# A hybrid transformer step on one core: the sums of squares behind seven attention heads, by rounded matmuls of high and low parts

**Profiler page.** One profiled execution on the slowest core, in us unless ns is written; L12 is line 12 of the kernel. 1 busy time (PEld: TensorE's weight loads), 2 busy tenths in 40 slices (PEclk: granted clock), 3 DMA queues, 4 the chain that ended last, 5 costly groups with the idle time before them and its releaser, 6 DMA issues.

```text
span 1775.3 us, 30237 instructions
## 1 busy us (share of the span) xinstructions
PE 1708.9 (96%) x11464; PEld 1603.3 (90%) x11464; DVE 1085.2 (61%) x1760; ACT 705.4 (40%) x1148; POOL 638.5 (36%) x317
## 2 busy tenths in 40 slices
PE   6999999899999999999999999999999999999996
PEld 4888888598989999889998899998999999999996
DVE  2677677757866515667367653635878871377824
ACT  4455555536332212232246454544363331133324
POOL 4222112256433332333554212123745333333344
PEclk8999999999999999999999999999999999999998
DMA  9312222521454213543211111111202222122221
GB/s 361 125 54 70 68 63 67 207 82 49 164 192 166 92 63 119 188 180 123 78 66 54 49 53 55 60 48 42 95 25 71 74 86 77 60 83 71 84 82 59
DMA packets 58024, 168.97 MB, mean 95 GB/s; under 512 B 7744, under 2 KB 19520, under 8 KB 57920
## 3 DMA queue, kind: packets, MB, share of 16 engines
q1 hardware_dynamic: 51584, 163.33, 27.0%
q10 hardware_dynamic: 6336, 4.20, 0.8%
HBM read 159.10 MB, written 4.72 MB: 92 GB/s over the span
## 4 chain that ended last, share of the span: by engine, by line
PE 69%; DVE 9%; ACT 6%; DVEq 5%; issue 4%; POOL 4%; ACTq 1%; DMA 1%; SPq 1%; POOLq 0%
PE pj L748 57%; POOL wlo L625 3%; DVEq L2285 2%; PE psO L1000 2%; PE mO L1233 2%; DVE pr L2299 1%; PE pfrow L773 1%; ACT pr L1574 1%; POOL ss L639 1%; PE psS L965 1%; DVEq L2298 1%; DVE sm L2286 1%; PE mS L1189 1%; ACT whi L1380 1%; DMA awr<-in_w_ada 1%
## 5 line engine op out<-in xcount | busy, mean ns | idle before, releaser
L587 POOL TENSOR_TENSOR wlo<-wraw,whi 128x1024 fp32r<-128x1024 f32 (+1 forms) x120 | 309.7, 2582 | 797.3 <-ACT whi L1380 795.2
L748 PE MATMUL pj<-Hh,whi 128*128 128x320 f32 x2240 | 536.6, 319 | 12.0 <-ACT Hh L1555 4.0
L748 PE MATMUL pj<-Hh,wlo 128*128 128x320 f32 x2240 | 518.7, 311 | 0.0
L748 PE MATMUL pj<-Hl,whi 128*128 128x320 f32 x2240 | 516.9, 311 | 0.9 <-POOL Hl L610 0.7
L748 PEld LDWEIGHTS pj<-Hh,whi 128*128 128x128 f32 x2240 | 375.0, 190 | 38.7 <-issue 27.4
L748 PEld LDWEIGHTS pj<-Hh,wlo 128*128 128x128 f32 x2240 | 379.2, 189 | 0.3
L748 PEld LDWEIGHTS pj<-Hl,whi 128*128 128x128 f32 x2240 | 378.2, 189 | 1.4 <-POOL Hl L610 1.0
L1380 ACT CAST whi<-wraw 128x1024 fp32r<-128x1024 f32 (+1 forms) x168 | 187.1, 1114 | 261.7 <-PE pj L748 227.7
L2205 DVE SCALAR_TENSOR_TENSOR fcv<-fus,vec,fcv 128x127 f32<-128x127 f32 (+1 forms) x176 | 222.3, 1304 | 15.1 <-issue 15.1
L748 PE MATMUL pj<-Gh,whi 128*128 128x320 f32 x704 | 168.4, 310 | 0.8 <-POOL wlo L625 0.8
L2067 DVE SCALAR_TENSOR_TENSOR X<-pj,mods,X 128x128 f32<-128x128 f32 (+5 forms) x114 | 43.1, 434 | 205.7 <-PE pj L748 205.5
(11 more groups left out here) (366 smaller groups left out, 2382.1 us busy)
## 6 DMA issues: line engine op xcount, KB each, us to landing
wraw<-in_w_up SPq DMA_DIRECT2D x84, 512.0 KB, 3.5
fwr<-in_w_ada SPq DMA_DIRECT2D x56, 512.0 KB, 5.4
wraw<-in_w_dn SPq DMA_DIRECT2D x32, 704.0 KB, 4.1
wraw<-in_w_qkv SPq DMA_DIRECT2D x24, 512.0 KB, 3.5
wraw<-in_w_mlin SPq DMA_DIRECT2D x24, 512.0 KB, 3.4
awr<-in_w_ada SPq DMA_DIRECT2D x16, 512.0 KB, 10.5
awr<-in_w_ada SPq DMA_DIRECT2D x16, 256.0 KB, 8.0
wraw<-in_w_wo SPq DMA_DIRECT2D x8, 512.0 KB, 3.6
```

What stands on the lines that cost most here:

```text
L587: nc.gpsimd.tensor_tensor(wlo[k][:, 0:width], wraw[k][:, 0:width], whi[k][:, 0:width].bitcast(F32), ALU.subtract).then_inc(w_lo, 1)
L748: last = mm(out[:, c, 0:HALF], w, x[:, j, c * HALF:(c + 1) * HALF], start=(j == 0 and n == 0), stop=(j == n_k - 1 and n == 2))
```

**Timings so far.**

| what | value |
|---|---|
| time, median of 3 runs | 1776.26 us (1775.89 to 1779.64) |
| span of the profiled execution (its own time is not given apart) | 1775.3 us |
| PE busy | 1708.9 us (96%) |
| DVE busy | 1085.2 us (61%) |
| ACT busy | 705.4 us (40%) |
| POOL busy | 638.5 us (36%) |
| chain that ended last | PE 69%, DVE 9%, ACT 6%, DVE's queue 5%, POOL 4% |
| matmuls of L1008, all 8 heads | 32 records, 432 ns each (median), from 130.6 to 365.6 us |

**Task.**

```python
def da_output(o, subln_w, lam_init, w_o):
    B, L = o.shape[:2]
    of = o.astype(jnp.float32)
    of = of * lax.rsqrt(jnp.mean(jnp.square(of), axis=-1, keepdims=True) + EPS) * subln_w
    of = of * (1.0 - lam_init)
    return of.astype(o.dtype).reshape(B, L, DA_V) @ w_o
```

**Change tried.** For heads 0 to 6, ACT writes the squares to `ss` as before, rounds them to `sqh` (two halves of 320 columns), and POOL writes the remainder to `sql`. Both lie in unused columns of `whi` and `wlo`. PE sums them with four rounded matmuls against `onesr` in place of two float32 ones. POOL's loop over the units is written out, with `square_lo(h - 1)` ahead of the split of unit 3h+4. Head 7 stays as it was. DVE writes `onesr` once, between `q_lo(0)` and `k_lo(0)`.

```diff
+            sqh = [whi[k][:, D:D + HALF] for k in range(2)]
+            sql = [wlo[k][:, D:D + HALF] for k in range(2)]
+            onesr = sb("onesr", [P, P], F32R, s)
...
-            split_run(U_QKV + 2, 3 * DA_HEADS, D)
+            def square_lo(h):
+
+                for c in range(2):
+                    pool.wait_ge(osq_hi, 2 * h + c + 1)
+                    last = nc.gpsimd.tensor_tensor(sql[c], ss[:, cols_of(c)], sqh[c].bitcast(F32), ALU.subtract)
+                last.then_inc(osq_ready, 1)
+
+            split_one(U_QKV + 2, D)
+            split_one(U_QKV + 3, D)
+            for h in range(DA_HEADS):
+                if h:
+                    square_lo(h - 1)
+                split_one(3 * h + 4, D)
+                if h + 1 < DA_HEADS:
+                    split_one(3 * h + 5, D)
+                    split_one(3 * h + 6, D)
...
                 for c in range(2):
-                    last = mm(psT[:, c, 0:HALF], ones[:, :], ss[:, c * HALF:(c + 1) * HALF], start=True, stop=True)
+                    part = slice(c * HALF, (c + 1) * HALF)
+                    if h + 1 < DA_HEADS:
+                        mm(psT[:, c, 0:HALF], onesr[:, :], sqh[c], start=True, stop=False)
+                        last = mm(psT[:, c, 0:HALF], onesr[:, :], sql[c], start=False, stop=True)
+                    else:
+                        last = mm(psT[:, c, 0:HALF], ones[:, :], ss[:, part], start=True, stop=True)
...
             def o_square(h):
                 act.drain()
-                fn(ss[:, :], O32[:, h, :], ACT.Square).then_inc(osq_ready, 1)
+                if h + 1 < DA_HEADS:
+                    fn(ss[:, :], O32[:, h, :], ACT.Square)
+                    act.drain()
+                    for c in range(2):
+                        nc.scalar.copy(sqh[c], ss[:, cols_of(c)]).then_inc(osq_hi, 1)
+                else:
+                    fn(ss[:, :], O32[:, h, :], ACT.Square).then_inc(osq_ready, 1)
...
             q_lo(0)
+            dve.wait_ge(ones_ready, 1)
+            ts(onesr[:, :], ones[:, :], 1.0, None, ALU.mult)
             k_lo(0)
```

More of the change, by code:

```diff
@@ L387, in hybrid_step @@
         ckc_hi = sem("ckc_hi")
-        o_full, o_free, osq_ready, onorm, rms_ready = (
-            sem(n) for n in ("o_full", "o_free", "osq_ready", "onorm", "rms_ready"))
+        o_full, o_free, osq_ready, osq_hi, onorm, rms_ready = (
+            sem(n) for n in ("o_full", "o_free", "osq_ready", "osq_hi", "onorm", "rms_ready"))
         (wg_in, wg_clear, tri_in, wgh_ready, wg_ready, g_done, g_copied, ax_ready, ln_ready, a_ready, gm_ready, gx_ready,
```

**Forecast.** It took PE, almost without a gap in the attention, as the bound. Late split 15.3 - saved 4.9 + ones 0.2 = +10.6 us; with some 0.25 us a head taken back, +9 us: 1785.3 us, range 1780.0 to 1789.5 us.

**After the run.** Change in run time: +1.1%.

The changed kernel takes 1794.59 us (median of 4 runs, 1792.54 to 1801.59) and the kernel before 1777.95 us in the runs beside it. The ratio is 1.0112, with a 95% interval of 1.0095 to 1.0128: the kernel became slower by 17 to 23 us, 20 us by the ratio (16.6 us between the medians).

What follows compares the result with a forecast made beforehand.

Steps and rivals of the forecast that it cites:

- The late split and its size: Attention, heads 1 to 6: POOL's split of unit 3h+4 ends late, so PE starts 2.55 us late, 15.3 us in all.
- The copy of the ones: DVE's writing of the ones for the rounded sums: costs some 0.2 us once.
- The sum: Whole kernel: 15.3 us lost to the late split, less 4.9 us saved, plus 0.2 us for the ones: +10.6 us.
- What later waits would take back: Later in each head: short waits of PE for DVE take back some 0.25 us a head, giving a forecast of +9 us.
- What the rounded sums save: Sums of squares, seven heads: four rounded matmuls take 0.7 us instead of 1.41 us, saving 0.7 us each, 4.9 us.
- Only the shorter matmuls count: Rival: PE is held at the split anyway, so it isn't late: 1771.4 us; faster by over 0.2% had chance 0.06.

**Why the kernel became slower, and why the forecast was too small.**

**The main cause.** In its queue GpSimd takes the low parts of a head's squares ahead of the split of a weight unit (the step that writes the unit's low part, `wlo`) that TensorE wants soon. The split ends late, TensorE stands idle for 2.61 us in each of six heads, and its granted clock then falls to 0.51 (1.2 GHz) over the next 3.4 us, which adds 1.39 us. Less the 0.48 us that the rounded sums save, a head takes 40.97 us instead of 37.52 us. With only the split put back ahead of the subtractions, a head took 37.87 us and the ratio to the kernel before fell from 1.0112 to 1.0013.

**The late split and its size: right.** The forecast said that TensorE would start 2.55 us late in six heads, from the end of the squares, two casts, two subtractions and one split. Measured: 2.61 us, six times. This was 15.6 us of the loss. The parts fit as well: from the end of the squares to the end of the split it took 5.05 us (240.28 - 235.23) where the forecast had 4.86 us. The copy of the ones took 0.22 us, as forecast.

**The sum: wrong, for a term that was left out.** The forecast took the wait of TensorE at its own length, 15.3 us. But the matmuls behind the wait ran at half clock: four pairs and a set of transposes took 3.33 us instead of 1.94 us. That is 1.39 us a head and 8.3 us in six heads, the largest part of the 11 us between +9 and +20 us; the next two steps are worth 1.1 and 1.5 us. With 17 unused matmuls run in the wait, TensorE was as late, but the clock stayed at 1.00 and a head took 0.88 us less, 5.3 us in six heads; the other 0.51 us went mostly to waits for VectorE that the half clock had covered. The same stretch had a DMA share of 0.51 at full pace there, so the transfers were not the cause. The Trainium skill, in TensorE: Matmul & The Clock Gate, section Part 1: The HAM clock gate, says that a gate halves the array's clock by how busy the engine has recently been; by the granted clock of 0.51 after the idle time and 1.00 with it filled, the traces agree.

**What later waits would take back: wrong.** The forecast let 0.25 us a head come back from waits of TensorE for VectorE. Only 0.07 us did (2.61 + 1.39 - 0.48 = 3.52 us against 3.45 us measured). The wait ahead of the transposes of v was 0.42 us in the kernel before and 0.46 us in the changed one. Behind the sums a wait of 0.38 us for ScalarE went and one of 0.28 us for VectorE came; the same 0.29 us stands in the kernel with the split first and no subtractions, and not in the one with float32 sums, so it comes with the shorter sums and not with GpSimd's work.

**What the rounded sums save: right in kind, too large.** The forecast gave four rounded matmuls 0.7 us. With two pairs of projection matmuls (0.58 us) around them they took 1.51 us, so they cost 0.93 us, against 1.41 us for float32. The saving is 0.48 us a head, 3.4 us in seven, not 4.9 us. With the split first, float32 sums took 3.5 us more than rounded ones (1782.88 against 1779.41 us).

**"Only the shorter matmuls count": not even with the split in place.** The forecast named one way to the other side: if the split weren't late for TensorE, only the shorter matmuls would count, and the kernel would take 1771.4 us. With the split ahead of the subtractions it isn't late, and the kernel was still 0.1% slower than before. While GpSimd subtracts, VectorE's rotation takes 1.23 us instead of 0.69 us and a one-column product 0.41 us instead of 0.16 us, and the transposes behind them wait (10.4 us in all instead of 3.0 us, and 4.3 us with the subtractions left out). With the split first and no subtractions, a head took 37.07 us, which is 37.52 - 0.45, and the ratio was 0.9986. The 0.80 us between 37.87 and 37.07 us is more than the 0.48 us that the change saves: float32 sums were the cheaper choice here. Whether the low parts can be had at a moment when VectorE isn't wanted was not tried. In the changed kernel this cost lies under the wait for the split and the slow stretch behind it. There, VectorE's scaling (L2326) took 2.71 us beside the moved split, and 0.55 us before, so its result was ready at 241.57 us, 0.5 us ahead of the transposes at 242.09 us:

```profile
237.91 2.71 DVE L2326 TENSOR_SCALAR pr<-pr,sm 128x640 f32<-128x640 f32 x1
240.69 0.88 DVE L2328 SCALAR_TENSOR_TENSOR pr<-pr,sm 128x640 f32<-128x640 f32 x1
```

The Trainium skill, in SBUF — State Buffer, section Who interferes with whom, says that GpSimd and VectorE share a port pair under an exclusive lock, and that a VectorE instruction contends for it with two SBUF inputs, if the GpSimd instruction reads SBUF, or in a two-port mode. The traces agree in kind: the delayed operations read two SBUF tensors or scale one (L2326), while a reciprocal with one input kept its 0.17 us in the midst of the subtractions, and L2326 ended near the split (237.91 + 2.71 = 240.62 us and 237.94 + 2.34 = 240.28 us; GpSimd's spans are rough).

**Not settled.** With the late split but no subtractions, TensorE waited 1.26 us in each of six heads. The clock stayed full in five of them and fell to 0.71 in the sixth, so the length of the wait alone doesn't decide; what does was not tested. Nor was the cause of the stretch at 0.74 ahead of head 1, which three of the profiled executions show (the changed kernel and the two with the split first whose sums are rounded).

**What to carry to other kernels.**

When work is put into an in-order queue, look for the item right behind it and ask who wants that one next; the price is the lateness of that item, not the length of the new work. Where TensorE is the busy engine, look at the granted clock behind a new idle stretch and price both, here 2.61 + 1.39 us. And before moving elementwise work to a lightly used GpSimd, look at what VectorE does at that moment: 2.14 us of subtractions cost 0.80 us a head by way of VectorE, although GpSimd was busy for a third of the time only.

**What the runs showed of the hardware that was not expected.**

- An idle stretch of 2.6 us was followed by 3.4 us at a granted clock of 0.50 to 0.57 in six heads of six, with the same work at full clock when 17 unused matmuls filled it. Behind idle stretches of 1.26 us the clock fell in one head of six.
- A product of one column on VectorE (L2296, 0.16 us when alone) lasts 2.34 us when it meets a split of GpSimd, and did so in the kernel before too, at 243.11 us (the two rows below).
- Four rounded matmuls of 320 columns cost 0.93 us on TensorE's path and two float32 ones 1.41 us: a third less, although the sum is split in twice as many.

```profile
243.06 2.37 POOL L587 TENSOR_TENSOR wlo<-wraw,whi 128x1024 fp32r<-128x1024 f32 x1 [10.44 <-ACT whi L1380]
243.11 2.34 DVE L2296 TENSOR_TENSOR sm<-sm,lam 128x1 f32<-128x1 f32 x1
```
